# Eight cached rows of a hybrid decoder step: how they are spread over two head stages

### What does this kernel compute?

```python
# h = RMSNorm(x); z = h @ w_in, split into q, k, v, gate of 4 retention heads and of 4 differential heads
o_ret, S_p = retention_prompt(rq, rk, rv)          # prompt: chunks of 128, state carried on
o_diff = diff_prompt(dq, dk, dv, lam)              # prompt: two softmax maps a head, a = p0 - lam * p1
# sample rows, for each of 8:
past_k = cache_k[l][page_table].reshape(DEC_BATCH, past, H_DIFF, 2, DH_DIFF)
past_v = cache_v[l][page_table].reshape(DEC_BATCH, past, H_DIFF, DV_DIFF)
s = jnp.einsum('bqhcd,bkhcd->bhcqk', q, k) * (DH_DIFF ** -0.5)
p = jax.nn.softmax(s, axis=-1); a = p[:, :, 0] - lam * p[:, :, 1]
o_diff = jnp.einsum('bhqk,bkhe->bqhe', a, v)
# y = x + concat(rmsnorm(o) * silu(gate)) @ w_out
```

### What was edited?

Row 5 goes from the differential stage to the retention stage. In the retention stage six rows start every 10 slots: keys in 8 slots, two pairs in each; values in 3 slots, with six, six and four pairs; the second and third of these rules mean that a slot of values also has two pairs of keys of the next row, except for the last row, whose values lie in slots 63 to 65 (slots 64 and 65 have no projection). Before, keys took 9 or 10 slots, values 6 (the last row 4), and a row started every 11 or 12 slots. In the differential stage the two rows that stay have their keys in 16 slots, one pair in each, where they had 8 or 10 slots with one or two pairs; values take 8 slots with two pairs in each, as before, but in slots 23 to 30 and 43 to 50. Nothing else is changed.

```diff
-RET_PLAN = [
-    (list(range(0, 9)), 8, [13, 14, 15, 16, 17, 18]),
-    (list(range(11, 21)), 20, [25, 26, 27, 28, 29, 30]),
-    (list(range(23, 33)), 32, [37, 38, 39, 40, 41, 42]),
-    (list(range(35, 45)), 44, [49, 50, 51, 52, 53, 54]),
-    (list(range(47, 57)), 56, [61, 62, 63, 64]),
+RET_PLAN = [(list(range(10 * r, 10 * r + 8)), 10 * r + 7, list(range(10 * r + 13, 10 * r + 16))) for r in range(6)]
+DIFF_PLAN = [
+    (list(range(0, 16)), 17, list(range(23, 31))),
+    (list(range(20, 36)), 37, list(range(43, 51))),
 ]
-DIFF_PLAN = [
-    (list(range(0, 10)), 9, list(range(14, 22))),
-    (list(range(12, 20)), 23, list(range(28, 36))),
-    (list(range(26, 36)), 37, list(range(42, 50))),
-]
-DIFF_ROWS = Rows(5, 3, DIFF_PLAN, SLOTS)
+DIFF_ROWS = Rows(6, 3, DIFF_PLAN, SLOTS)
```

### What does the profiler show before the change?

One profiled execution on the slowest core, in us unless ns is written; L12 is line 12 of the kernel. 1 busy time (PEld: TensorE's weight loads), 2 busy tenths in 40 slices (PEclk: granted clock), 3 DMA queues, 4 the chain that ended last, 5 costly groups with the idle time before them and its releaser, 6 DMA issues. The chain is left out here.

```text
span 2113.8 us, 28626 instructions
## 1 busy us (share of the span) xinstructions
PE 1682.2 (80%) x8308; PEld 1259.1 (60%) x8308; DVE 1120.2 (53%) x1972; ACT 730.8 (35%) x1939; POOL 1024.6 (48%) x1912
## 2 busy tenths in 40 slices
PE   6778888978889766776888778888788877439998
PEld 2256656655657455664666556666666666307887
DVE  2555565755666345566755767455554553361211
ACT  3232222322322223444444445455554544211100
POOL 4747685766666356564646555454254441140000
PEclk9989899989999878988999889999999996769999
DMA  7752656647455332213341334112200000244442
GB/s 289 250 168 76 198 175 199 201 144 236 151 188 189 110 110 65 65 55 123 118 115 36 95 105 125 55 41 82 78 16 16 16 11 11 69 129 130 131 137 71
DMA packets 168773, 241.93 MB, mean 114 GB/s; under 512 B 15314, under 2 KB 82011, under 8 KB 168611
## 3 DMA queue, kind: packets, MB, share of 16 engines
q1 hardware_dynamic: 163218, 223.38, 33.7%
q0 software_dynamic: 5408, 16.85, 2.0%
HBM read 211.89 MB, written 28.28 MB: 114 GB/s over the span
## 5 line engine op out<-in xcount | busy, mean ns | idle before, releaser
L589 POOL TENSOR_TENSOR s_ring<-s_ring,s_q_row 128x1024 f32<-128x1024 f32 x128 | 316.1, 2485 | 81.6 <-DMA s_ring<-in_cache_k 78.9
L1563 PE MATMUL s_z<-g_w_hi,s_h_hi 128*128 128x512 f32 x512 | 235.3, 460 | 53.6 <-DVE s_gate L1457 35.5
L1062 PE MATMUL s_z<-g_w_hi,s_h_hi 128*128 128x512 f32 x512 | 232.8, 455 | 15.6 <-DVE s_h_lo L964 11.8
L596 DVE TENSOR_REDUCE s_scores<-s_ring 128x16 f32<-128x1024 f32 x128 | 153.3, 1212 | 114.8 <-POOL s_ring L589 114.8
L1565 PE MATMUL s_z<-g_w_hi,s_h_lo 128*128 128x512 f32 x512 | 214.0, 418 | 0.0
L1564 PE MATMUL s_z<-g_w_lo,s_h_hi 128*128 128x512 f32 x512 | 213.4, 417 | 0.0
L1319 ACT ACTIVATE s_p<-s_sc,s_neg_max 128x1024 f32<-128x1024 f32 (+4 forms) x192 | 166.9, 870 | 128.3 <-DVE s_neg_max L1484 73.2
L1064 PE MATMUL s_z<-g_w_hi,s_h_lo 128*128 128x512 f32 x512 | 209.5, 409 | 0.0
L1063 PE MATMUL s_z<-g_w_lo,s_h_hi 128*128 128x512 f32 x512 | 209.2, 409 | 0.0
L1611 PE MATMUL s_o<-s_v,s_aT 128*128 128x128 f32 x1088 | 164.1, 294 | 25.5 <-ACT s_aT L1300 25.5
L1611 PEld LDWEIGHTS s_o<-s_v,s_aT 128*128 128x128 f32 x1088 | 156.4, 207 | 45.2 <-ACT s_aT L1300 33.8
(11 more groups left out here) (242 smaller groups left out, 3643.4 us busy)
## 6 DMA issues: line engine op xcount, KB each, us to landing
s_ring<-in_cache_k SPq DMA_DIRECT2D x256, 256.0 KB, 2.8
s_ring<-in_cache_v SPq DMA_DIRECT2D x256, 256.0 KB, 2.8
w_raw<-in_w_in SPq DMA_DIRECT2D x8, 2048.0 KB, 8.9
s_w_raw<-in_w_in SPq DMA_DIRECT2D x56, 256.0 KB, 4.6
s_u_in<-u_scratch SPq DMA_DIRECT2D x17, 512.0 KB, 4.0
x_in<-in_x_prompt SPq DMA_DIRECT2D x16, 512.0 KB, 4.8
s_table<-c_rope_ret SPq DMA_DIRECT2D x64, 128.0 KB, 3.2
u_scratch<-s_gate POOLq DMA_DIRECT2D x32, 256.0 KB, 2.7
```

Of the source, the lines that this page charges most:

```text
L589: pool.tensor_tensor(slot[:], slot[:], bc(R.q_row[:].unsqueeze(1), [P, 2, 512]), ALU.mult).then_inc(R.keys_times_q, 1)
L596: dve.tensor_reduce(R.scores[r % 2][:, 2 * j:2 * j + 2, :], R.slot(("k", r, j))[:].rearrange("p i (s f) -> p i s f", f=DH), AX, ALU.add).t ...
L1062: pe.matmul(b[:], hi[:, c, :], g.w_hi[:, wc, :], start=(wc == 0), stop=False)
L1563: pe.matmul(z_bank[:], hi[:, c, :], g.w_hi[:, wc, :], start=(wc == 0), stop=False)
```

### What were the times without the change?

| | before |
|---|---|
| median of 3 runs | 2116.42 us |
| the profiled execution | 2115.8 us |
| its span | 2113.8 us |
| TensorE busy | 1682.2 us, 80% |
| VectorE busy | 1120.2 us, 53% |
| ScalarE busy | 730.8 us, 35% |
| GpSimd busy | 1024.6 us, 48% |
| moved by DMA | 241.93 MB, mean 114 GB/s |

### Faster or slower?

Change in run time: +2.4%.

The kernel after the change takes 2167.51 us, the median of 4 runs (2166.12 to 2168.28), against 2116.28 us for the kernel before beside it: ratio 1.0242, 95% interval 1.0221 to 1.0263. It is slower by 51 us.

The account below looks back on a forecast made before the run. TensorE was taken to set the pace in both stages, with rows costing their products plus waits put into its order. About 55 us less and 35 us more gave 2116 - 20 = 2096 us, between 2070 and 2124 us.

Parts of the forecast that it names:

- 55 us saved in the differential stage: Differential stage: 28 us from keys one pair a slot, 21 us from one row fewer, perhaps 6 us from longer value slots.
- 35 us added in the retention stage: Retention stage: sixth row's products, page waits and chain waits, 12 us for squeezed values, 4 us for two bare slots.
- The squeeze of a row's values into three slots: Retention stage: up to eight pairs (4.2 MB) in a slot of about 9.3 us; 2 us more a row, 12 us.
- the ring of seven: Retention stage's page ring: claimed to even out only part of the squeeze's demand of over 400 GB/s.
- The strongest way to the other side: Retention value bursts at DMA rate, 250 GB/s: 10 us a row more, 60 us in all, about 2140 us; slower 0.16.
- the 21 us of the moved row: Differential stage: one row fewer saves TensorE 9.4 us of value products and 11.9 us of page waits.
- A row moved into the retention stage: Retention stage, TensorE: sixth row adds 8.7 us of products, 2.8 us of page waits, 7.6 us of softmax-chain and closing waits.
- 7.6 us of chain waits: Retention stage, TensorE: the sixth row's waits at its softmax chain and closing step, (26.7 + 11.2)/5 us.
- the 4 us that the prediction put on the bare slots at the end: End of the retention stage: 4 us added for the last two slots, which have no projection.
- Keys one a slot in the differential stage: First part of the differential stage: one pair a slot eases GpSimd, VectorE and the late gate, saving 28 us.
- The row that left the differential stage: Differential stage: one row fewer takes 21 us off TensorE's value products and their page waits.
- its neighbour's longer slots: Differential stage: the first row's values, now in longer slots, perhaps save 6 us more.

### Why was the prediction wrong?

It forecast 2096 us, faster by 20 us, from 55 us saved in the differential stage and 35 us added in the retention stage. Measured were 26 us saved and 77 us added: 2167.5 us against 2116.3 us. Both sums failed. The main cause of the loss is that a row's 16 pairs of value pages were squeezed into three slots, closer than SyncE can issue their loads at 2.16 us a pair: with page loads that cost SyncE 1.13 us a pair, the loss was 18 us in place of 51. These are the steps.

**The squeeze of a row's values into three slots was put at 2 us a row; it is the main cause of the loss.** With five rows in the retention stage and three in the differential one as before, but the five on the new rhythm (a row every 10 slots, keys in 8, values in 3), the kernel took 2146.7 us against 2113.8 us, ratio 1.0161: 33 of the 51 us with no row moved. With all of the change kept and the values of a row spread over five slots, it took 2140.7 us, 27 us above the kernel before in place of 51. The prediction saw that a slot would ask for eight pairs, over 400 GB/s, and trusted the ring of seven to even out so much of it that 2 us a row were left. But the ring is refilled only as its places are used, and what refills it is slow: in the bursts SyncE issued one pair after another without a pause, each in 2.16 us or a little more, at least 17 us for eight pairs, where slots outside the bursts took 5 to 14 us. The longest slot of each such burst took 16 to 20 us, and the waits of the value products for pages went from 14.2 to 70.2 us. What part of the 33 us lies with the keys, squeezed from 9 or 10 slots into 8, was not tried apart.

**The strongest way to the other side named the right place and the wrong limit.** It said that the bursts would run at the DMA's rate, 250 GB/s, cost 60 us, and lead to 2140 us where only the 21 us of the moved row come back. That sum does not come out as written: 2116 + 60 - 21 is 2155 us, and with the 19 us put on the moved row in the retention stage it is 2174 us, near what was measured. The trace after does show 243 GB/s, which fits so well that it was my first theory too. It is not the DMA engines' limit. With only half of each value page loaded, the kernel was slower still, 2189.1 us, at 150 GB/s and 0.49 of the engines' time. With the bytes kept and one of the two reads of a page number left out of each pair, SyncE's time for a pair fell from 2.16 to 1.56 us, the rate rose to 331 GB/s with packets of the same 84 ns, the page waits of the retention stage fell to 37.2 us and the time to 2137.1 us. With one load in place of two a pair took 1.13 us and the kernel 2128.4 us. So SyncE's pace set the rate. That 512 KB every 2.16 us are just 243 GB/s is partly chance: from 350 to 395 us a pair came every 2.3 us, the pages make up 215 of the 243 GB/s, and tables, stores and other loads the rest. About 30 us of the loss (ratio 1.0242 down to 1.0101) hang on the pace. These two edits reach the loads of keys as well: GpSimd's waits for key pages, which the prediction left out of its sum for this stage, had grown from 24.4 to 80.1 us, and fell to 45.9 and 43.9 us. The kernel before was not run with the same edits, and it might gain a part of this too. The Trainium skill, page Perfetto Trace Analysis, section "What 'DMA-bound' means", keeps two such limits apart, the DMA engines and the issuing engine's sequencer; this case agrees that they are two, and the half pages and the merged loads tell which one it was. By that section the sequencer's track would then be full of DMA issues; the measurement differs: a load shows only 0.33 us of the 1.08 us that half a pair takes, and the rest is the reads of page numbers and the checks and register steps around them.

**A row moved into the retention stage was priced at 19 us (8.7 us of products, 2.8 us of page waits, 7.6 us of chain waits); it cost more.** The sixth row lengthened that stage from 658.3 us, with five rows on the same rhythm, to 699.1 us, by 40.8 us, of which some is the burst again and 9 us lie behind the last projection product of the stage, where 34.6 us passed with six rows and 25.6 us with five. (Before it was 31.3 us, and nothing speaks against the 4 us that the prediction put on the bare slots at the end. Its 7.6 us of chain waits did not come: these waits fell from 37.9 to 31.6 us for all rows together.) The price was short in the kernel before as well: its 63 distances between slots add up to 582 us, and 63 slots without a row, at 6.75 to 7 us, would be 425 to 441 us, so that five rows cost some 28 to 31 us each, an estimate from the slot lengths. The step that failed is to take a row's price from TensorE's waits at the row's own lines. The keys have no line on TensorE, and yet a slot with two pairs of keys takes 8.5 to 9.0 us. One pair need not cost anything: seven slots of the kernel before that held one pair took 6.4 to 6.7 us. The change has two pairs of keys in 48 slots of this stage, where there were 31; no run tells what this alone adds. The changed kernel in a stretch with keys in every slot, and in one where only the last row's softmax chain is left (busy time of TensorE, its weight loads, VectorE, ScalarE, GpSimd, then granted clock, DMA share and GB/s):

```profile
150.00:190.00 40.00, 33.93 (x156) 26.81 (x155) 24.04 (x52) 9.31 (x31) 31.99 (x22) 0.93 0.22 68
745.00:785.00 40.00, 40.00 (x206) 32.91 (x206) 22.61 (x62) 13.01 (x43) 16.12 (x39) 1.00 0.19 64
```

Without pages to work on, TensorE is busy for all of the 40 us at a granted clock of 1.00, that is 2.4 GHz; with keys GpSimd is busy for 32 of 40 us, VectorE waits for its products, and TensorE's 33.9 us are stretched by a mean granted clock of 0.93.

**Keys one a slot in the differential stage were put at 28 us; they gave nothing.** The projection waited 35.5 us for the gate before and 34.3 us after, and with the two rows that stay put back on their old slots the kernel took 2167.4 us, the same. The rows read were right, the cause behind them was not. The longest of these waits after the change, on VectorE:

```profile
850.62 1.22 DVE L596 TENSOR_REDUCE s_scores<-s_ring 128x16 f32<-128x1024 f32 x1 [8.08 <-POOL s_ring L589]
851.76 0.28 DVE L1450 SCALAR_TENSOR_TENSOR s_gate<-s_th,s_z 128x128 f32<-128x128 f32 x1
```

on GpSimd, where the instructions of the norm and the rotation fill the time from the first line to the second:

```profile
838.49 0.58 POOL L1377 TENSOR_TENSOR s_ssq<-s_ssq,g_pool_c 128x8 f32<-128x8 f32 x1 [6.90 <-DVE s_ssq L1454]
...
848.25 4.65 POOL L589 TENSOR_TENSOR s_ring<-s_ring,s_q_row 128x1024 f32<-128x1024 f32 x2 [0.18 <-POOL s_zqk L493]
```

and on TensorE:

```profile
852.09 0.80 PE L1556 MATMUL s_z<-g_w_hi,s_h_hi 128*128 128x512 f32 x1 [8.22 <-DVE s_gate L1450]
```

GpSimd first does the norm and the rotation of two tiles, 9.8 us of small steps, and only then the key product; VectorE waits for it with the gate step behind. One pair in the slot makes it wait as two did, since what it waits for is the work ahead of the pair. GpSimd's waits for key pages, on which the prediction laid the blame, fell from 54.5 to 19.9 us over the whole stage, and the gate wait stayed.

**The row that left the differential stage was put at 21 us and its neighbour's longer slots at 6 us; the waits went, the time did not follow.** The page waits of the value products fell further than forecast, from 35.6 us to none, and 9.4 us of products left with the row, 45 us together. The stage got 26 us shorter: the waits for the combined scores rose from 64.8 to 79.1 us and those for the keys' copies from 22.0 to 35.9 us. With the old slots for the two rows, 20.1 us of page waits were back and the time was still the same.

What stays open is how the last 18 us above the kernel before divide, which are left with one load a pair (2128.4 us against 2110.4 us): the DMA engines at 0.97 of their time, the key slots of the sixth row and the two slots at the end were not tried apart.

### What carries over to other kernels?

Before loads are packed closer, divide the time of a slot by what one load costs the engine that issues it, with its register reads and waits, read from the spacing of issues in a stretch where that engine never pauses; a rate in GB/s that just fits may be no more than the load's size over that spacing. Halving the bytes with the number of loads kept, and halving the loads with the bytes kept, tell the two limits apart. And price a piece of work that is woven into a pipeline by the length of the slots that hold it against slots that do not, not by the waits at its own lines; work that delays an engine two steps away has no line there.

### What did the runs show of the hardware?

- Loads whose address comes from a register: two reads of a page number, a wait that is already met and two loads of 256 KB cost SyncE 2.16 us; with one read 1.56 us; with one read and one load of 512 KB 1.13 us. The loads of 256 KB show 0.33 us each, that of 512 KB 0.37 us.
- A load of 64 partitions was not cheaper to issue than one of 128: the load itself shows 0.47 us on SyncE where it was 0.33 us, the distance within a pair rose from 0.52 to 0.67 us, and between pairs from 1.64 to 1.78 us.
- In the bursts the DMA engines moved 331 to 334 GB/s over 30 us while busy for 0.97 to 1.00 of it, and 358 GB/s from 370 to 380 us with one load a pair. The Trainium skill, page DMA: Bandwidth & Descriptors, section Specifications, gives about 358 GB/s as the limit of the memory for one core. The trace does not agree that this is a limit here: the changed kernel moved 413 GB/s over 10 us of its setup, where it loads weights, and the measurement decides.

```profile
23.00:33.00 10.00, 9.80 (x36) 3.27 (x35) 0.95 (x2) 3.83 (x7) 2.61 (x10) 1.00 1.05 413
```
